# Fused MLP units: a product's high-part matmuls between the low-part matmuls of the up tile ahead of it

**Trace summary.** The page is one execution under the profiler, slowest core; times in us unless marked ns, Lnnn a source line. Parts: engine busy times, 40 slices in busy tenths (PEclk is TensorE's granted clock), DMA queues, the critical chain, the costliest instruction groups (busy, mean ns, idle before and its releaser), DMA issues.

```text
span 2115.2 us, 27044 instructions
## 1 busy us (share of the span) xinstructions
PE 2100.7 (99%) x10922; PEld 1804.4 (85%) x10922; DVE 1753.4 (83%) x1489; ACT 1196.1 (57%) x1066; POOL 191.9 (9%) x155
## 2 busy tenths in 40 slices
PE   9999999999999999999999999999999999999998
PEld 8888888988888888888888788889888888888886
DVE  5555549978988988989878887797889989989887
ACT  5443445456656665656455565445655666666562
POOL 3000000300000000000030131102000000000000
PEclk9999999999999999999999999999999999999999
DMA  9445546578889889888746778776788888888884
GB/s 315 172 140 200 174 162 221 195 229 271 249 230 289 244 242 278 258 236 239 271 140 199 218 219 242 252 228 218 206 253 259 257 237 262 250 266 251 229 250 164
DMA packets 241761, 487.37 MB, mean 230 GB/s; under 512 B 7856, under 2 KB 7856, under 8 KB 240624
## 3 DMA queue, kind: packets, MB, share of 16 engines
q1 hardware_dynamic: 204928, 406.61, 54.1%
q0 software_dynamic: 36288, 78.39, 20.2%
q10 hardware_dynamic: 432, 0.79, 0.1%
HBM read 483.66 MB, written 2.10 MB: 230 GB/s over the span
## 4 chain that ended last, share of the span: by engine, by line
PE 96%; DVE 2%; DMA 1%; ACT 1%; issue 0%; POOL 0%; DVEq 0%; ACTq 0%
PE ps L680 58%; PE ps L1008 8%; PE ps L1010 8%; PE ps L1014 8%; PE ps L888 2%; PE ps L943 1%; PE ps L945 1%; PE ps L950 1%; PE ps L1203 1%; PE ps L1209 1%; PE ps L1205 1%; PE ps L1223 1%; PE ps L1230 1%; PE ps L1225 1%; DMA raw<-in_gla_w_in_dram 1%; PE ps L755 1%
## 5 line engine op out<-in xcount | busy, mean ns | idle before, releaser
L680 PE MATMUL ps<-X,hi 128*128 128x512 f32 (+1 forms) x3008 | 697.2, 377 | 2.7 <-ACT work L1631 1.2
L680 PEld LDWEIGHTS ps<-X,hi 128*128 128x128 f32 x3008 | 549.2, 188 | 102.7 <-ACT work L1631 1.4
L1514 ACT ACTIVATE hi<-raw 128x2048 fp32r<-128x2048 f32 x196 | 372.6, 1915 | 233.9 <-DVE raw L2182 152.0
L2168 DVE TENSOR_TENSOR lo<-raw,hi 128x2048 fp32r<-128x2048 f32 x196 | 444.7, 2286 | 20.4 <-PE ps L1014 11.2
L680 PE MATMUL ps<-X,lo 128*128 128x256 f32 x2816 | 386.9, 283 | 0.0
L680 PEld LDWEIGHTS ps<-X,lo 128*128 128x128 f32 x2816 | 373.2, 191 | 12.8
L1787 DVE TENSOR_TENSOR lo<-raw,hi 128x2048 fp32r<-128x2048 f32 x104 | 237.5, 2296 | 107.9 <-ACT hi L1312 102.9
L1312 ACT ACTIVATE hi<-raw 128x2048 fp32r<-128x2048 f32 x119 | 226.1, 1914 | 155.9 <-PE ps L680 115.8
L2168 DVE TENSOR_TENSOR lo<-up_raw,hi 128x2048 fp32r<-128x2048 f32 x112 | 256.0, 2286 | 32.3 <-PE ps L680 32.3
L1498 ACT ACTIVATE hi<-up_raw 128x2048 fp32r<-128x2048 f32 x112 | 214.2, 1913 | 24.6 <-PE ps L1014 11.2
L1008 PE MATMUL ps<-hi,forms 128*128 128x512 f32 x448 | 175.4, 392 | 0.4 <-issue 0.4
(11 more groups left out here) (282 smaller groups left out, 2820.6 us busy)
## 6 DMA issues: line engine op xcount, KB each, us to landing
raw<-in_mlp_w_dram SPq DMA_DIRECT2D x144, 1024.0 KB, 7.9
up_raw<-in_mlp_w_dram SPq DMA_DIRECT2D x112, 1024.0 KB, 7.7
raw<-in_mlp_w_dram POOLq DMA_DIRECT2D x56, 1024.0 KB, 9.3
raw<-in_gla_w_in_dram SPq DMA_DIRECT2D x48, 1024.0 KB, 5.4
raw<-in_attn_w_qkv_dram SPq DMA_DIRECT2D x47, 1024.0 KB, 5.1
raw<-in_attn_w_o_dram SPq DMA_DIRECT2D x16, 1024.0 KB, 5.5
raw<-in_gla_w_o_dram SPq DMA_DIRECT2D x16, 1024.0 KB, 6.5
raw<-in_gla_w_in_dram POOLq DMA_DIRECT2D x8, 1024.0 KB, 8.9
```

What stands on the lines that cost most here:

```text
L680: return pe.matmul(o, w, m, start=start, stop=stop)
L1514: act.activation(hi[:, P_AT[p] % 4], raw[:, slot], ACT.Copy).then_inc(hi_ready, 2 if p == PRODUCTS - 1 else 1)
L2168: dve.tensor_tensor(lo[:, at % 3], src, hi[:, at % 4].bitcast(F32), ALU.subtract).then_inc(lo_ready, n)
```

**Old kernel.**

| | us |
|---|---|
| median of 3 runs | 2119.42 (2118.57 to 2119.55) |
| the profiled execution, its own time | 2116.98 |
| its span, first to last instruction | 2115.2 |
| PE busy in the span | 2100.7 (99%) |
| DVE busy | 1753.4 (83%) |
| ACT busy | 1196.1 (57%) |
| one fused unit, start to start (all but the first of each MLP) | 41.3 |

**Reference program.**

```
def squared_relu_mlp(x, w1, w2):
    return jnp.square(jax.nn.relu(x @ w1)) @ w2

for i in range(DEPTH):
    ...
    h = layer_norm(DN_ALPHA * h + y, ...)
    f = squared_relu_mlp(h, mlp_w1[i], mlp_w2[i])
    h = layer_norm(DN_ALPHA * h + f, ...)
```

**Modification.** A new function `tile_with_product` takes the place of `up_tile` followed by `fg_product` for (U0, P0), (U1, P1) and (U2, P2). P3, U3, P4, P5 and P6 stay as they were. The same matmuls run with the same operands; their order differs, and so does the place of the waits.

```
+            def tile_with_product(g, j, p, bank, stationary, waits):
+                at, pat = U_AT[j], P_AT[p]
+                start = p < 2
+                acc = ps[:, bank, :]
+                pe.wait_ge(hi_ready, 4 * g + at + 1)
+                for k in range(KPT):
+                    for i in range(4):
+                        mm(ps[:, i, :], hi[:, at % 4, k, blk(i)], X[:, 4 * j + k, :, :], j == 0 and k == 0, False)
+                pe.wait_ge(lo_ready, 4 * g + at + 1)
+                for w in waits:
+                    pe.wait_ge(*w)
+                pe.wait_ge(hi_ready, 4 * g + pat + 1)
+                for k in range(KPT):
+                    for s, moving in enumerate(stationary(k)):
+                        for i in (2 * s, 2 * s + 1):
+                            m = mm(ps[:, i, 0:SEQ], lo[:, at % 3, k, blk(i)], X[:, 4 * j + k, 0, :],
+                                   False, 4 * j + k == KT - 1)
+                        if k == KPT - 1 and s:
+                            m.then_inc(w_used, 1)
+                        pe.matmul(acc, moving, hi[:, pat % 4, k, :], start=start and k == 0 and s == 0, stop=not start,
+                                  skip_group_check=not start)
+                pe.wait_ge(lo_ready, 4 * g + pat + 1)
+                ...
+                m.then_inc(w_used, 1)
...
-                up_tile(g, 1)
-                pe.wait_ge(res_added, r if at_start else r + before[5])
-                pe.wait_ge(form_lo, formed + FORM_LO[S1])
-                fg_product(g, 1, BANK + 1, form(S1), True)
...
+                tile_with_product(g, 1, 1, BANK + 1, form(S1), ((res_added, r if at_start else r + before[5]),
+                                  (form_lo, formed + FORM_LO[S1])))
```

More of the change, by code:

```diff
@@ L1016, in fg_product @@
                 m.then_inc(w_used, 2 if p == PRODUCTS - 1 else 1)
+            def tile_with_product(g, j, p, bank, stationary, waits):
[20 more added lines that the diff above has]
+                pe.wait_ge(lo_ready, 4 * g + pat + 1)
+                for k in range(KPT):
+                    a_hi, a_lo = stationary(k)
+                    m = pe.matmul(acc, a_hi, lo[:, pat % 3, k, :], start=False, stop=k == KPT - 1 or not start,
+                                  skip_group_check=not start)
+                m.then_inc(w_used, 1)
             def fused(m, i, c, at_start=False):
@@ L1036, in fused @@
                 pe.wait_ge(halves_added, 2 * n - 2 if at_start else 2 * n)
[L1037 to L1042, removed]
-                up_tile(g, 1)
-                pe.wait_ge(res_added, r if at_start else r + before[5])
-                pe.wait_ge(form_lo, formed + FORM_LO[S1])
-                fg_product(g, 1, BANK + 1, form(S1), True)
[L1047 to L1050, removed]
+                tile_with_product(g, 0, 0, BANK, first(), ((halves_added, 2 * n),
+                                  (res_added, r if at_start else r + before[6]), (f_lo, done + 2)))
+                tile_with_product(g, 1, 1, BANK + 1, form(S1), ((res_added, r if at_start else r + before[5]),
+                                  (form_lo, formed + FORM_LO[S1])))
+                tile_with_product(g, 2, 2, BANK, form(S2), ((res_added, r + here[0]), (form_lo, formed + FORM_LO[S2])))
                 pe.wait_ge(f_lo, done + 4)
```

**Forecast.** PE, busy 99% of the span, was taken as the bound. 2117.0 profiled + 23.5 of waits - 1.8 of spacing = 2138.7, plus 2.4 for the median of the runs: 2141.1 us, range 2129.6 to 2148.5.

**Outcome.** Change in run time: +1.3%.

The changed kernel takes 2147.27 us (median of 4 runs, 2145.04 to 2147.64), the kernel before 2118.99 in the runs beside it; the ratio is 1.0131, 95% interval 1.0119 to 1.0142. It is 28 us slower; 2141.1 was forecast, with a range of 2129.6 to 2148.5. The two profiled executions lie 30.3 us apart: that of the kernel before (2116.98) is 2.0 us under the median of its runs, that of the changed kernel (2147.25) is at its median.

A forecast was written before the change was run, and what follows sets the result against it.

The forecast's parts named there:

- The wait for S1: PE stalls at U1's low part until DVE's low part of S1 ends: 1.64 us in 12 even units, 19.7 us.
- The first unit of each MLP: Same S1 wait there: 2.33 us, of which 0.42 was paid before, so 2 x 1.91 = 3.8 us lost.
- The spacing: Matmul distances in interleaved tiles: 0.025 us saved per tile, 70 tiles, 1.8 us saved; ends 13.3 saved, 5.6 lost.
- The other moved waits: Later requests at P0 and P2, later releases: 0.3 us stop at U0 in even units, within S1's stall; nothing more.
- A: Between longer neighbours matmuls close up to their columns: 0.34 us saved a tile, 23.8 us, time 2119.1; chance 0.04.
- B: Each change of matmul kind lays a load open: 0.08 us at 8 places a tile, 45 us more, 2188; chance 0.07.
- C: S1's stall doesn't come because DVE gets to S1 earlier: 2117.3 us, or down to 2103; chance 0.06.

The follow-up runs named there:

- the wait alone: Kernel before with one wait for S1's low part added ahead of U1's low part, no matmul moved: 2143.4 us, ratio 1.0111.
- the slow wait last: Changed kernel with PE's waits reordered, the high tile's first, that for S1's form or the freed bank last: 2144.3 us, ratio 1.0123.
- S1 earlier: Changed kernel with DVE's low part of S1 placed before the sum for S3 and lo of P1: 2125.0 us, ratio 1.0028.
- the kernel without waits: Changed kernel with three DVE moves: S1's low part, last two products of odd units, and weight sum for P2 earlier: 2119.4 us, ratio 1.0000.
- four and two: Changed kernel with three DVE moves, four low-part matmuls then two product ones in all 84 tiles: 2114.1 us; in odd units alone, without DVE moves: 2116.8 us.
- eight and four: Changed kernel with three DVE moves, eight low-part matmuls then four of the product: 2119.2 us, ratio 1.0000.

**Why the prediction held, point by point.**

**The wait for S1** was the right mechanism at the right place, and in the twelve even units nearly at its size: 1.64 us forecast, 1.67 with the wait alone, 1.86 in the changed kernel. The 0.2 us between is the wait instructions behind it, 0.12 by the run with the slow wait last, and the tiles' own spacing, 0.04. That DVE's chain doesn't move was shown by the timelines, and that DVE's order sets the wait, by the run with S1 earlier. 19.7 us were forecast for these units, 22.4 came.

**The first unit of each MLP** is the term that was mis-sized most: 1.91 us forecast, 3.6 came, 3.4 us more for the two. The wait itself was right (1.94 in the one of the two with the wait alone whose clock stayed at 1.00). What the prediction left out is the clock, which it put at nothing without a word: I read a granted clock of 1.00 in the kernel before, and did not ask what a wait of 2 us, which that stretch doesn't have, would do to it.

**The spacing**: 0.025 us a tile saved was forecast, 0.014 lost came (a third of an odd unit's 0.041), and 1.8 us saved forecast for 70 tiles against some 1.0 lost. The sign was wrong; the argument that the distances show nothing to hide behind a longer neighbour held for two and one, and I then took the excess behind the low part as something that goes. With two and one it stayed: the low part and the product's high part together take 3.76 us in an odd unit, where they took 3.75. That another grouping would gain could not be read from before.

**The other moved waits** cost nothing in the changed kernel, as forecast, since S1's wait covers them. As soon as that is gone the one at U0 costs 0.5 us an even unit, where the step gave 0.3, and U2 costs some 0.6 in each first unit, where the step gave nothing of its own.

**The rivals**: A (the spacing gives it back, 0.34 us a tile) is excluded by the odd units' 0.014 lost, and by the kernel without waits, 2119.4 and no gain. B (a load open at each change of kind, 45 us) is excluded by the odd units' 0.04 us. C (DVE works ahead) is excluded by the 14 waits.

Together: 8.5 us more came in the units of the profiled execution than the 21.7 forecast: 3.4 in the first units, 2.7 in the other even ones, and 2.4 that the odd units lost or the spacing did not give. The medians are only 6.2 us over the forecast: it started from the median of before, 2.4 us above the profiled execution whose stretches it counted, and the median of the changed kernel lies at its profiled execution.

That 2147.3 lies inside the range is in part luck. The 7.4 us of room above 2141.1 were made by the spacing alone, 1.8 not saved and 5.6 lost; the larger part of what filled them is the clock behind the waits of the first units and the wait instructions, which no term had priced.

**What to carry to other kernels.**

Before interleaving two steps, list for each operand of the later one when it is ready and when it is now asked for, and look at the engine with the fullest unit first. Moving one of that producer's steps ahead of two others was worth 22 us here, and the interleaving itself 1.7 at best. Leave as few wait instructions as possible behind the one that is released last, and allow for a stall of some 2 us to cost more than its length, here up to 3.6 us for 1.9.

**What I had not expected of the hardware.**

A wait of PE of 1.8 to 2.2 us was followed, in five of the cases told of here, by 3.41 us at a granted clock of 0.50 (both first units of the changed kernel, one of two with the wait alone and one of its even units, one with the slow wait last), and the price in two pairs of first units was 1.55 and 1.52 us; in two cases of 2.1 us it was not. Nor was it behind the longest wait of PE in the kernel before, in the second layer's mixer:

```profile
PE ps L680 <- DVE gla_v_lo L2541: 2.2, 1, 2.2
```

At the end of the kernel the last two waits, of 1.4 and 1.3 us, were followed by it in some of the profiled executions and not in others.

The distance of matmuls depends on how many of a kind stand together, without order in the number: by a third of a unit's difference, a tile of 16 low and 8 high matmuls costs 14 ns more than in two rows of their kind when taken two and one, 20 ns less when taken four and two, 7 ns more when taken eight and four.

A wait instruction that stands behind the one released last adds to the time from the end of the producer's record to the first matmul: 0.25 us in the changed kernel, 0.14 with one wait instruction fewer behind it, and 0.12 us a unit came back.
